# First stage of a hybrid DeltaNet and differential attention layer: two constants ahead of the first tile, the others behind tiles of x, four PSUM banks for the transposed tiles

## The chip, the cores and the metric

The kernel runs on all 8 NeuronCores of one Trainium2 chip. Each core computes 256 of the 2048 output rows and nothing is exchanged between cores: core c gets the tokens up to the end of its own rows, padded with zeros in front to 2048, and computes keys, values and the recurrence over all of them. The metric is device time in microseconds of the slowest core.

## The reference, cut to what matters

```
h    = rmsnorm(x, norm_w)                       # x (2048, 1024)
proj = h @ w_in                                 # q k v z of group A, b, a; q k v z of group B
qkv  = silu(causal_conv(gq gk gv))              # depthwise, 4 taps
beta = sigmoid(gb);  g = -exp(a_log) * softplus(ga + dt_bias)
o_a  = chunk_gated_delta_rule(l2norm(gq), l2norm(gk), gv, g, beta)     # 4 heads x 128
o_b  = softmax differential attention, causal, ALiBi                   # 4 heads, q/k 2 x 64, v 128
o_a  = rmsnorm(o_a) * silu(gz);  o_b = rmsnorm(o_b) * (1 - lam_init) * silu(dz)
x    = x + concat(o_a, o_b) @ w_out
out  = rmsnorm(x, final_norm_w)
```

## The kernel before

**Tiling.** The 2048 tokens of a core are 16 tiles of 128 tokens. A weight group is 1024 x 128 (a head and one of its eight kinds), split into a high and a low fp16 part; four groups stand in SBUF, all loaded through one staging buffer, wst. Projections go in blocks of 512 tokens and are cut into pieces (four for a whole block, six wide matmuls or the same work in narrow ones each).

**The first stage.** Each tile of x goes through these steps, and in the order lists each has a name:

- xq: SyncE (SP, which issues all DMAs) loads tile i of x into one of four buffers of SC; ScalarE squares it with a running sum; GpSimd turns the sum into the inverse root (L1681, L1683).
- xa: VectorE multiplies tile, inverse root and norm row (nwrow, kept in kd) into xn, two buffers in vb (L1375).
- xb: TensorE transposes the tile in two halves of four 128 x 128 blocks (L799) into two PSUM banks, TB. ScalarE copies each half to fp16, xTh (L1044). VectorE subtracts that from the bank into xTl (L1383) and counts x_lo once, after the second half.
- ba: TensorE multiplies the tile with the 8 columns of b and a (L812 to L815); it waits for x_lo of this tile.

The b/a weights are split first (wbah on ScalarE, wbal on VectorE). ScalarE, VectorE, TensorE and GpSimd all begin by waiting for the eight constants of const_in: ident, the norm row, wba, a_log, dt_bias, headc, cw and tri.

**What sets the order.** schedule() gives every step a position, turn[i] for tile i, and each engine executes its list sorted by position, strictly in order. Two parts of these lists matter here. TensorE has xb 0, ba 0, xb 1, ba 1, xb 2, ba 2, xb 3, ba 3, then the pieces of the first projection with xb 4, ba 4, xb 5 and so on between them; ba of a tile always stands before xb of the next. ScalarE has xq 0, xq 1, xq 2, xb 0, w 0 (high part of weight group 0), xq 3, xb 1, xq 4, xb 2, w 1, xq 5, xb 3, xq 6, xb 4, w 2, xq 7, xb 5. SP has xq 0, xq 1, xq 2, wl 0 (load of weight group 0), xq 3, xq 4, wl 1, xq 5, xq 6, wl 2, xq 7, xq 8, wl 3, xq 9 to xq 15, and then nothing until the gates. SP's load of tile i waits until tile i - 4 is normalised, and a weight load until the low part of the group before is made.

Thirteen late constants (masks, level, diag, keys, norm rows, the lambda rows) are issued right behind tile 5 (L654). The gates, after ba 15, need them, and so do the scores of the attention (keys, diag). After the first stage the same banks TB serve other transposes, and the banks ZB serve the gates and the solve of the DeltaNet chunks.

Of the kernel before, what the change touches and what calls it, by code (L numbers as in the profile page):

```python
# [21 lines left out]
ALU = mybir.AluOpType  # L22
# [4 lines left out]
P = 128  # L27
L = 2048
D = 1024
H = 4  # L30
KT = D // P
NT = L // P
# [3 lines left out]
GC = 4  # L36
# [13 lines left out]
W_SCALE = 256.0  # L50
# [229 lines left out]
SCHEDULE = [step for _, _, step in PLACED]  # L280
# [44 lines left out]
PJ_PLACES = {key: (b, n) for b in range(2) for n, key in enumerate(PJ_BANKS[b])}  # L325
TURN_UNITS = {}
for _step in SCHEDULE:
    if _step[0] == "xb":
        for _half in range(2):
            TURN_UNITS["xb", _step[1], _half] = len(TURN_UNITS)  # L330
    elif _step[0] in ("gates", "tv", "tk", "oq", "pt", "ota", "otb"):
        TURN_UNITS[_step] = len(TURN_UNITS)
TURN_KEYS = list(TURN_UNITS)
SQ_UNITS = number(("gram", "y"))
# [39 lines left out]
def build(nc, x_d, w_d, wba_d, conv_d, wout, norm_w, a_log, dt_bias, gdn_norm_w, lambda_q1, lambda_k1, lambda_q2,  # L374
# [3 lines left out]
    with ctx:  # L378
# [3 lines left out]
        def sem(name):  # L382
            return ctx.enter_context(nc.semaphore(name))


        xTh = sb("xTh", [P, KT, L], F16)
        xTl = sb("xTl", [P, KT, L], F16)
# [40 lines left out]
        ident = sb("ident", [P, P])  # L428
        tri = sb("tri", [P, P])
# [6 lines left out]
        keys = sb("keys", [P, L])  # L436
        diag = sb("diag", [P, OT, P])
# [50 lines left out]

        const_in, late_in, ones_set = sem("const_in"), sem("late_in"), sem("ones_set")
        x_in = [sem(f"x_in{u}") for u in range(4)]  # L490
# [4 lines left out]
        pj = [sem("pj0"), sem("pj1")]  # L495
        turned = [sem("turned0"), sem("turned1")]
        sq_mm, z_mm = sem("sq_mm"), sem("z_mm")
# [51 lines left out]
        def turn_freed(key):  # L549

            if key[0] == "xb":
                return x_lo, key[1] + 1
            if key[0] == "gates":
                return g_act, 5
            if key[0] in ("ota", "otb"):
                return f_lo, turned_unit(*key)
            if key[0] in ("tv", "tk"):
                return {"tv": vb_s, "tk": kd_s}[key[0]], NG * key[1] + key[2] + 1
            if key[0] == "oq":
                return q_sq, key[1] + 1  # L560
            return pt_lo, NG * (OT * key[1] + key[2]) + key[3] + 1
# [24 lines left out]
        def turn_bank(key):  # L586
            n = TURN_UNITS[key]
            return TB[n % 2], turned[n % 2], n // 2 + 1

        def turn_wait(pe, key):  # L590

            n = TURN_UNITS[key]
            if n >= 2:
                pe.wait_ge(*turn_freed(TURN_KEYS[n - 2]))

# [27 lines left out]
        TUZ = 2 * LEVELS - 1  # L623
        CONST, LATE = 8, 13
        heads = lambda a: a.rearrange("p (h n) -> p h n", h=H)
# [4 lines left out]
        def _(sp):  # L630
            sp.dma_start(xs[:, 0, :], x_d[0:P, :]).then_inc(x_in[0], 16)
            for dst, src in ((ident[:], c_ident), (nwrow, norm_w.to_broadcast([P, D])), (wba, wba_d),
                             (alog, a_log.to_broadcast([P, H])), (dtb, dt_bias.to_broadcast([P, H])),
                             (headc[:], c_head), (cw[:], conv_d), (tri[:], c_tri)):
                sp.dma_start(dst, src).then_inc(const_in, 16)

            late = [(after[:], c_after), (upto[:], c_upto), (block_[:], c_block), (id16[:], c_id16),
                    (level_f, c_level), (diag[:], c_diag), (keys[:], c_keys),
                    (gnw[:], gdn_norm_w.to_broadcast([P, P])), (dnw[:], diff_norm_w.to_broadcast([P, P]))]
# [4 lines left out]
            for kind, *a in ORDER["sync"]:  # L644
                if kind == "xq":
# [5 lines left out]
                    sp.dma_start(xs[:, i % 4, :], x_d[i * P:(i + 1) * P, :]).then_inc(x_in[i % 4], 16)  # L651
                    if i == 5:
                        for dst, src in late:
                            sp.dma_start(dst, src).then_inc(late_in, 16)  # L654
                elif kind == "wl":
                    (w,) = a
# [34 lines left out]
                elif kind == "tput":  # L691
                    h, half = a
# [68 lines left out]
        def _(pe):  # L761
            pe.wait_ge(const_in, 16 * CONST)
            pe.wait_ge(ones_set, 1)
# [26 lines left out]
            for kind, *a in ORDER["tensor"]:  # L790
# [11 lines left out]
                elif kind == "ba":  # L802

                    (i,) = a
                    if i == 0:
                        pe.wait_ge(ba_split, 1)
                    pe.wait_ge(x_lo, i + 1)
                    rows, first = slice(i * P, (i + 1) * P), i * 4 * H
# [18 lines left out]
                elif kind == "conv":  # L827
                    h, j, p = a
                    key = (kind, h, j)
                    if j < 2 * NG:  # L830
                        tb, w = j % NG, WEIGHT_AT[h, W_K if j < NG else W_V]
                        if h == 0 and p == 0:

                            pe.wait_ge(x_lo, GC * (tb + 1))
                        project(key, p, PIECES["conv"], w, wide(key, w, slice(tb * BLK, (tb + 1) * BLK), BLK))
                    else:
                        w = WEIGHT_AT[h, W_Q]
                        project(key, p, PIECES["q"], w, wide(key, w, slice(L - OWN - HALO, L), OWN + HALO))
# [203 lines left out]
        def _(act):  # L1042
            def a_(out_, in_, func=ACT.Copy, **kw):
                return nc.scalar.activation(out_, in_, func, **kw)  # L1044

            act.wait_ge(const_in, 16 * CONST)
            act.wait_ge(ones_set, 1)
            a_(wbah, wba, scale=W_SCALE).then_inc(ba_hi, 1)

            for kind, *a in ORDER["scalar"]:  # L1050
# [6 lines left out]
                elif kind == "xb":  # L1057
                    (i,) = a
                    for half in range(2):
                        src, done, n = turn_bank(("xb", i, half))  # L1060
                        act.wait_ge(done, n)
                        a_(xTh[:, 4 * half:4 * half + 4, i * P:(i + 1) * P],
                           src[:].rearrange("p (k n) -> p k n", k=4)).then_inc(x_hi, 1)
                elif kind == "w":
                    (w,) = a
# [221 lines left out]
        def _(dve):  # L1287
            dve.memset(zeros[:], 0.0)
            dve.memset(nhalf[:], -0.5)
            dve.memset(ones[:], 1.0).then_inc(ones_set, 1)  # L1290
            dve.wait_ge(const_in, 16 * CONST)
            dve.wait_ge(ba_hi, 1)
            dve.scalar_tensor_tensor(out=wbal, in0=wba, scalar=W_SCALE, in1=wbah, op0=ALU.mult,
                                     op1=ALU.subtract).then_inc(ba_split, 1)

# [72 lines left out]
            for kind, *a in ORDER["vector"]:  # L1368
# [8 lines left out]
                elif kind == "xb":  # L1377
                    (i,) = a
                    for half in range(2):
                        src = turn_bank(("xb", i, half))[0]  # L1380
                        at = (slice(None), slice(4 * half, 4 * half + 4), slice(i * P, (i + 1) * P))
                        dve.wait_ge(x_hi, 2 * i + half + 1)
                        op = dve.tensor_tensor(xTl[at], src[:].rearrange("p (k n) -> p k n", k=4), xTh[at],  # L1383
                                               ALU.subtract)
                    op.then_inc(x_lo, 1)
                elif kind == "w_low":
# [171 lines left out]
                elif kind == "sc":  # L1558
# [4 lines left out]
                    dve.wait_ge(done, value)  # L1563
                    dve.wait_ge(late_in, 16 * LATE)

# [110 lines left out]
        def _(pool):  # L1676
            pool.wait_ge(ones_set, 1)
            pool.wait_ge(const_in, 16 * CONST)

# [155 lines left out]
```

## Time and profile before

| | us |
|---|---|
| median of 3 runs | 896.57 |
| lowest and highest run | 892.29, 900.69 |
| profiled execution: span of the slowest core | 889.3 |
| spans of the 8 cores | 880.0 to 889.3 |

The span is from the first to the last instruction. For the profiled execution the page gives its span and no time of its own; the runs' times contain what lies around the span, and their median is 7.3 us above it. In the rows further down PE is TensorE's matmul side, PEld its weight loads, DVE VectorE, ACT ScalarE, POOL GpSimd and SPq the queue of SyncE.

### The profile page before, as it was taken

To read this page: it belongs to the slowest core of one execution; us is meant where nothing else is said; L and a number is where in the kernel's file an instruction comes from. 1 tells how busy PE (TensorE), PEld (TensorE's weight loads), DVE (VectorE), ACT (ScalarE), POOL (GpSimd) and SP (SyncE) were. 2 spreads that over 40 slices of the span, in tenths; PEclk is the share of its full clock that TensorE was granted. 3 is DMA by queue.
4 is the path that set the end of the run, shared out by engine and by line. 5 is a ranking of instruction groups with operands and counts; after the bars stand their busy time and mean duration, and the time that the engine had idled before them with its cause. 6 is when DMAs were issued, how large, how long until landed. Compare 5 with 4: busy or idle time off the path is not lost. (4 is left out here: it accounts for less than half of the span.)

```text
span 889.3 us, 16236 instructions; the slowest of 8 cores (880.0 to 889.3 us)
## 1 busy us (share of the span) xinstructions
PE 736.8 (83%) x6093; PEld 543.2 (61%) x6093; DVE 526.8 (59%) x1209; ACT 348.5 (39%) x766; POOL 229.8 (26%) x472
## 2 busy tenths in 40 slices
PE   1588858897698987989889988999899788897684
PEld 1355635576665643879657545898666458895551
DVE  2476654647678556456577556465885464466724
ACT  3364342334445322334353333353543323254511
POOL 2122025261211354311121627111205371102011
PEclk9989969989999998999999999999999999999998
DMA  5632021212201103012010121030100221012301
GB/s 174 232 127 72 1 61 53 49 50 63 63 25 29 30 23 82 25 60 67 4 50 15 27 56 61 31 97 1 53 15 16 64 70 37 1 51 94 106 25 47
DMA packets 46076, 49.05 MB, mean 55 GB/s; under 512 B 28912, under 2 KB 33712, under 8 KB 45872
## 3 DMA queue, kind: packets, MB, share of 16 engines
q1 hardware_dynamic: 46000, 48.02, 18.1%
q8 instruction: 49, 0.80, 0.4%
q14 instruction: 27, 0.22, 0.1%
HBM read 40.90 MB, written 7.11 MB: 54 GB/s over the span
## 5 line engine op out<-in xcount | busy, mean ns | idle before, releaser
L786 PE MATMUL bank<-xTh,W 128*128 128x512 f16 (+2 forms) x896 | 286.1, 375 | 2.5 <-ACT raw L1044 2.2
L786 PE MATMUL bank<-xTl,W 128*128 128x512 f16 (+2 forms) x448 | 168.3, 376 | 0.0
L786 PEld LDWEIGHTS bank<-xTh,W 128*128 128x128 f16 x896 | 90.3, 101 | 84.9 <-issue 14.8
L786 PE MATMUL bank<-W,xTh 128*128 128x128 f16 x1280 | 116.1, 220 | 2.0 <-DVE W L1297 1.2
L786 PE MATMUL bank<-W,xTl 128*128 128x128 f16 x640 | 112.0, 220 | 0.0
L786 PEld LDWEIGHTS bank<-W,xTh 128*128 128x128 f16 x1280 | 101.9, 99 | 4.2 <-DVE W L1297 1.4
L1741 POOL TENSOR_TENSOR TU<-TC,block 128x512 f32<-128x512 f32 x32 | 46.1, 1465 | 148.4 <-PE bank L958 131.7
L1509 DVE COPY_PREDICATED TU<-level,bank 128x512 f32<-128x512 uint8 x64 | 45.1, 726 | 38.6 <-PE bank L926 38.5
L786 PEld LDWEIGHTS bank<-xTl,W 128*128 128x128 f16 x448 | 45.0, 100 | 32.9 <-issue 3.7
L908 PE MATMUL bank<-TU,A 128*128 128x128 f32 x384 | 57.1, 296 | 9.6 <-POOL TU L1741 5.2
L908 PEld LDWEIGHTS bank<-TU,A 128*128 128x128 f32 x384 | 53.1, 209 | 16.2 <-POOL TU L1741 7.5
L786 PEld LDWEIGHTS bank<-W,xTl 128*128 128x128 f16 x640 | 63.0, 98 | 0.0
L1570 DVE CUSTOM_DVE_ANT_0 SC<-bank,keys 128x512 f32<-128x512 f32 x64 | 40.8, 638 | 32.5 <-PE bank L982 31.7
L1044 ACT ACTIVATE Ys<-bank 128x512 f32<-128x512 f32 x48 | 28.6, 596 | 74.3 <-PE bank L908 74.3
L1297 DVE SCALAR_TENSOR_TENSOR kkv<-bank,kkv 64x512 f16<-64x512 f32 (+1 forms) x48 | 33.1, 689 | 39.2 <-ACT kkv L1044 38.6
L1297 DVE SCALAR_TENSOR_TENSOR W<-wst,W 128x512 f16<-128x512 f32 x64 | 46.1, 728 | 12.7 <-ACT W L1044 12.2
L924 PE MATMUL bank<-TU,Ys 128*128 128x128 f32 x256 | 50.3, 278 | 0.0
L926 PE MATMUL bank<-Ys,TU 128*128 128x128 f32 x256 | 49.9, 277 | 0.0
L1044 ACT ACTIVATE kkv<-bank 64x512 f16<-64x512 f32 (+1 forms) x48 | 28.4, 592 | 52.3 <-PE bank L786 51.8
L1420 DVE SCALAR_TENSOR_TENSOR Cv<-raw,cw,Cv 128x512 f32<-128x512 f32 x48 | 47.8, 996 | 1.4
L1044 ACT ACTIVATE raw<-bank 128x512 f32<-128x512 f32 (+1 forms) x36 | 20.7, 574 | 65.8 <-PE bank L786 65.7
L1044 ACT ACTIVATE vn<-bank 128x128 f32<-128x128 f32 x64 | 17.8, 278 | 68.9 <-PE bank L958 68.7
(211 smaller groups left out, 1439.1 us busy)
## 6 DMA issues: line engine op xcount, KB each, us to landing
wst<-in_w SPq DMA_DIRECT2D x32, 512.0 KB, 3.6
SC<-in_x SPq DMA_DIRECT2D x16, 512.0 KB, 5.7
A<-g_scr SPq DMA_DIRECT2D x16, 256.0 KB, 4.1
a_scr<-A SPq DMA_DIRECT2D x16, 256.0 KB, 2.2
wst<-in_w_out SPq DMA_DIRECT2D x8, 512.0 KB, 3.3
keys<-in_c_keys SPq DMA_DIRECT2D x1, 1024.0 KB, 8.1
A<-a_scr SPq DMA_DIRECT2D x64, 8.0 KB
TC<-t_scr SPq DMA_DIRECT2D x16, 64.0 KB, 4.1
```

Source lines behind the costliest of these rows:

```text
L786: mm = pe.matmul(dst, lhs, rhs, start=start, stop=stop)
L908: mm = pe.matmul(SQ[:, c * P:(c + 1) * P], A[:, GC * g + c, :], TU[:, g % 2, 1, c, :], start=True, stop=True)
L924: pe.matmul(ZB[half][:, c * P:(c + 1) * P], Ys[:, 2 * half + c, :], T_[:, 2 * half + c, :], start=True, stop=True)
L926: mm = pe.matmul(ZB[half][:, (2 + c) * P:(3 + c) * P], T_[:, 2 * half + c, :], Ys[:, 2 * half + c, :], start=True, stop=True)
L1044: return nc.scalar.activation(out_, in_, func, **kw)
L1297: return dve.scalar_tensor_tensor(out=dst, in0=src, scalar=scale, in1=hi, op0=ALU.mult, op1=ALU.subtract)
L1420: op = dve.scalar_tensor_tensor(out=dst, in0=src, scalar=tap_w, in1=dst, op0=ALU.mult, op1=ALU.add)
L1509: op = dve.copy_predicated(TU[:, g % 2, :, cs, :], level[:, v, :, :][:, :, None, :].to_broadcast([P, 2, 2, P]), ZB[half][:].rearrange("p ( ...
L1570: dve.tensor_tensor_reduce(SC[:, m, cols], src[:, 0:front * P], keys[:, cols], 1.0, -3e38, ALU.add, ALU.max, sm[:, at + b:at + b + 1]).the ...
L1741: op = pool.tensor_tensor(TU[:, g % 2, side, :, :].rearrange("p c (b j) -> p c b j", b=NB), rows, mask, ALU.mult)
```

## The change

Three things are changed in the first stage. The norm row and ident are loaded right behind tile 0 and are the only constants that TensorE and VectorE wait for; the six others come behind tile 1, and the split of the b/a weights waits for them after tile 0. Eleven of the late constants move from behind tile 5 to behind tile 12, and keys and diag, with a semaphore of their own, behind tile 15. The transposed halves go round four banks (the two of TB and the two of ZB), each counted as freed by itself.

```diff
-        for _half in range(2):
-            TURN_UNITS["xb", _step[1], _half] = len(TURN_UNITS)
...
+TURN_BANKS = [[], [], [], []]
+        if step[0] == "xb":
+            for half in range(2):
+                TURN_BANKS[(2 * step[1] + half) % 4].append(("xb", step[1], half))
+        elif step[0] in ("gates", "tv", "tk", "oq", "pt", "ota", "otb"):
+            TURN_BANKS[other].append(step)
+            other = 1 - other
...
             if key[0] == "xb":
-                return x_lo, key[1] + 1
+                return x_lo, 2 * key[1] + key[2] + 1
...
-            n = TURN_UNITS[key]
-            return TB[n % 2], turned[n % 2], n // 2 + 1
+            b, n = TURN_PLACES[key]
+            return (TB[b] if b < 2 else ZB[b - 2]), turned[b], n + 1
...
             sp.dma_start(xs[:, 0, :], x_d[0:P, :]).then_inc(x_in[0], 16)
-            for dst, src in ((ident[:], c_ident), (nwrow, norm_w.to_broadcast([P, D])), (wba, wba_d),
-                             (alog, a_log.to_broadcast([P, H])), (dtb, dt_bias.to_broadcast([P, H])),
-                             (headc[:], c_head), (cw[:], conv_d), (tri[:], c_tri)):
-                sp.dma_start(dst, src).then_inc(const_in, 16)
+            for dst, src in ((nwrow, norm_w.to_broadcast([P, D])), (ident[:], c_ident)):
+                sp.dma_start(dst, src).then_inc(pre_in, 16)
...
                     sp.dma_start(xs[:, i % 4, :], x_d[i * P:(i + 1) * P, :]).then_inc(x_in[i % 4], 16)
-                    if i == 5:
+                    if i == 1:
+                        for dst, src in const:
+                            sp.dma_start(dst, src).then_inc(const_in, 16)
+                    if i == NT - 4:
                         for dst, src in late:
                             sp.dma_start(dst, src).then_inc(late_in, 16)
+                    if i == NT - 1:
+                        for dst, src in ((keys[:], c_keys), (diag[:], c_diag)):
+                            sp.dma_start(dst, src).then_inc(keys_in, 16)
...
-            pe.wait_ge(const_in, 16 * CONST)
+            pe.wait_ge(pre_in, 16 * PRE)
...
-                    pe.wait_ge(x_lo, i + 1)
+                    pe.wait_ge(x_lo, 2 * (i + 1))
...
-            act.wait_ge(const_in, 16 * CONST)
             act.wait_ge(ones_set, 1)
-            a_(wbah, wba, scale=W_SCALE).then_inc(ba_hi, 1)
...
+                    if i == 0:
+                        act.wait_ge(const_in, 16 * CONST)
+                        a_(wbah, wba, scale=W_SCALE).then_inc(ba_hi, 1)
...
-            dve.wait_ge(const_in, 16 * CONST)
-            dve.wait_ge(ba_hi, 1)
-            dve.scalar_tensor_tensor(out=wbal, ...)
+            dve.wait_ge(pre_in, 16 * PRE)
...
-                    op.then_inc(x_lo, 1)
+                        dve.tensor_tensor(xTl[at], ..., ALU.subtract).then_inc(x_lo, 1)
+                    if i == 0:
+                        dve.wait_ge(const_in, 16 * CONST)
+                        dve.wait_ge(ba_hi, 1)
+                        dve.scalar_tensor_tensor(out=wbal, ...).then_inc(ba_split, 1)
...
-                    dve.wait_ge(late_in, 16 * LATE)
+                    dve.wait_ge(keys_in, 16 * KEYS)
...
             pool.wait_ge(ones_set, 1)
-            pool.wait_ge(const_in, 16 * CONST)
```

## Rows read from the trace of the kernel before

**Rows 1.** The page, its first line.
```profile
span 889.3 us, 16236 instructions; the slowest of 8 cores (880.0 to 889.3 us)
```
**Rows 2.** Spans and granted clocks of the cores.
```profile
core 3: 889.2 us, clock 0.957
```
**Rows 3.** Busy time by stage: us, PE, PEld, DVE, ACT, POOL, clock, DMA, GB/s.
```profile
32.00:52.00 20.00, 11.68 (x70) 6.82 (x70) 5.20 (x7) 5.17 (x9) 2.22 (x4) 0.74 0.45 161
52.00:108.00 56.00, 50.44 (x557) 34.85 (x556) 40.12 (x55) 27.50 (x54) 10.11 (x16) 1.00 0.21 75
```
**Rows 4.** Timeline, 13 to 21 us: start, duration, instruction, [idle before <-releaser].
```profile
13.23 0.26 ACT L1044 ACTIVATE A<-A 128x64 f16<-128x64 f32 x1 [10.82 <-DMA tri<-in_c_tri]
...
16.12 1.06 ACT L1044 ACTIVATE Ys<-SC 128x1024 bf16<-128x1024 f32 x1
...
17.02 1.94 PE L799 MATMUL bank<-ident,vb 128*128 128x128 f32 x8 [17.02 <-DVE vb L1375]
...
18.14 0.60 ACT L1044 ACTIVATE xTh<-bank 128x512 f16<-128x512 f32 x1 [0.88 <-PE bank L799]
```
**Rows 5.** DMAs issued, 0 to 5.9: us to landing; norm row; x2, issued 5.4.
```profile
kd<-in_norm_w SPq DMA_DIRECT2D x1, 512.0 KB, 5.4
...
SC<-in_x SPq DMA_DIRECT2D x1, 512.0 KB, 10.7
```
**Rows 6.** DMA packets of 2 to 3 us, then of 7 to 10 us.
```profile
DMA packets 80, 0.33 MB, mean 328 GB/s; under 512 B 0, under 2 KB 0, under 8 KB 80
...
DMA packets 204, 0.01 MB, mean 3 GB/s; under 512 B 204, under 2 KB 204, under 8 KB 204
```
**Rows 7.** Timeline of TensorE, 16 to 57 us.
```profile
28.52 1.95 PE L799 MATMUL bank<-ident,vb 128*128 128x128 f32 x8
...
36.98 0.63 PE L786 MATMUL bank<-xTl,W 128*128 128x512 f16 x1
...
37.89 0.38 PE L786 MATMUL bank<-xTl,W 128*128 128x512 f16 x1
38.10 0.38 PE L786 MATMUL bank<-xTh,W 128*128 128x512 f16 x1
46.81 0.20 PE L813 MATMUL bank<-A,xTh 128*128 128x16 f16 x1 [8.32 <-DVE xTl L1383]
...
47.26 0.59 PE L786 MATMUL bank<-xTh,W 128*128 128x512 f16 x1
...
49.77 1.72 PE L799 MATMUL bank<-ident,vb 128*128 128x128 f32 x8
...
55.91 1.04 PE L799 MATMUL bank<-ident,vb 128*128 128x128 f32 x8
```
**Rows 8.** Timeline of SP and ScalarE, 23 to 44 us.
```profile
23.59 0.43 SPq L654 DMA_DIRECT2D after<-in_c_after  x1
...
30.79 0.67 SPq L651 DMA_DIRECT2D SC<-in_x  x1
...
43.80 1.06 ACT L1044 ACTIVATE Ys<-SC 128x1024 bf16<-128x1024 f32 x1 [12.70 <-DMA SC<-in_x]
```
**Rows 9.** The same square, timeline of core 1.
```profile
42.66 1.06 ACT L1044 ACTIVATE Ys<-SC 128x1024 bf16<-128x1024 f32 x1 [15.05 <-DMA SC<-in_x]
```
**Rows 10.** Waits until 110 us: total, times, longest; cores 1, 3 and 7.
```profile
PE bank L813 <- DVE xTl L1383: 23.3, 14, 11.8
...
PE bank L813 <- DVE xTl L1383: 19.2, 13, 8.0
...
PE bank L813 <- DVE xTl L1383: 17.6, 13, 6.3
```
**Rows 11.** Timeline, load of tile 12 and square of tile 13.
```profile
61.64 0.33 SPq L651 DMA_DIRECT2D SC<-in_x  x1
...
83.03 1.04 ACT L1044 ACTIVATE Ys<-SC 128x1024 bf16<-128x1024 f32 x1
```
**Rows 12.** Timeline of VectorE, 106 to 108 us.
```profile
106.84 0.55 DVE L1311 CAST level<-TU 128x768 uint8<-128x768 f32 x1
```

More of the change, by code:

```diff
@@ L325, with place_turned @@
 PJ_PLACES = {key: (b, n) for b in range(2) for n, key in enumerate(PJ_BANKS[b])}
-TURN_UNITS = {}
-for _step in SCHEDULE:
-    if _step[0] == "xb":
-        for _half in range(2):
-            TURN_UNITS["xb", _step[1], _half] = len(TURN_UNITS)
-    elif _step[0] in ("gates", "tv", "tk", "oq", "pt", "ota", "otb"):
-        TURN_UNITS[_step] = len(TURN_UNITS)
-TURN_KEYS = list(TURN_UNITS)
+TURN_BANKS = [[], [], [], []]
+def place_turned():
+    other = 0
+    for step in SCHEDULE:
+        if step[0] == "xb":
[4 more added lines that the diff above has]
+            other = 1 - other
+place_turned()
+TURN_PLACES = {key: (b, n) for b in range(4) for n, key in enumerate(TURN_BANKS[b])}
 SQ_UNITS = number(("gram", "y"))
@@ L487, in build @@
         KS, TR, DS, OO = (RB[:, n * P:(n + 1) * P] for n in range(4))
-        const_in, late_in, ones_set = sem("const_in"), sem("late_in"), sem("ones_set")
+        pre_in, const_in, late_in, keys_in, ones_set = [sem(n) for n in (
+            "pre_in", "const_in", "late_in", "keys_in", "ones_set")]
         x_in = [sem(f"x_in{u}") for u in range(4)]
@@ L495, in build @@
         pj = [sem("pj0"), sem("pj1")]
-        turned = [sem("turned0"), sem("turned1")]
+        turned = [sem(f"turned{b}") for b in range(4)]
         sq_mm, z_mm = sem("sq_mm"), sem("z_mm")
@@ L586, in turn_bank @@
         def turn_bank(key):
-            n = TURN_UNITS[key]
-            return TB[n % 2], turned[n % 2], n // 2 + 1
+            b, n = TURN_PLACES[key]
+            return (TB[b] if b < 2 else ZB[b - 2]), turned[b], n + 1
         def turn_wait(pe, key):
-            n = TURN_UNITS[key]
-            if n >= 2:
-                pe.wait_ge(*turn_freed(TURN_KEYS[n - 2]))
+            b, n = TURN_PLACES[key]
+            if n:
+                pe.wait_ge(*turn_freed(TURN_BANKS[b][n - 1]))
         def sq_wait(pe, key):
@@ L623, in build @@
         TUZ = 2 * LEVELS - 1
-        CONST, LATE = 8, 13
+        PRE, CONST, LATE, KEYS = 2, 6, 11, 2
         heads = lambda a: a.rearrange("p (h n) -> p h n", h=H)
@@ L631, in _ @@
             sp.dma_start(xs[:, 0, :], x_d[0:P, :]).then_inc(x_in[0], 16)
-            for dst, src in ((ident[:], c_ident), (nwrow, norm_w.to_broadcast([P, D])), (wba, wba_d),
-                             (alog, a_log.to_broadcast([P, H])), (dtb, dt_bias.to_broadcast([P, H])),
-                             (headc[:], c_head), (cw[:], conv_d), (tri[:], c_tri)):
-                sp.dma_start(dst, src).then_inc(const_in, 16)
+            for dst, src in ((nwrow, norm_w.to_broadcast([P, D])), (ident[:], c_ident)):
+                sp.dma_start(dst, src).then_inc(pre_in, 16)
+            const = [(wba, wba_d), (alog, a_log.to_broadcast([P, H])), (dtb, dt_bias.to_broadcast([P, H])),
+                     (headc[:], c_head), (cw[:], conv_d), (tri[:], c_tri)]
+            assert len(const) == CONST
             late = [(after[:], c_after), (upto[:], c_upto), (block_[:], c_block), (id16[:], c_id16),
-                    (level_f, c_level), (diag[:], c_diag), (keys[:], c_keys),
+                    (level_f, c_level),
                     (gnw[:], gdn_norm_w.to_broadcast([P, P])), (dnw[:], diff_norm_w.to_broadcast([P, P]))]
@@ L832, in _ @@
                         if h == 0 and p == 0:
-                            pe.wait_ge(x_lo, GC * (tb + 1))
+                            pe.wait_ge(x_lo, 2 * GC * (tb + 1))
                         project(key, p, PIECES["conv"], w, wide(key, w, slice(tb * BLK, (tb + 1) * BLK), BLK))
@@ L1290, in _ @@
             dve.memset(ones[:], 1.0).then_inc(ones_set, 1)
-            dve.wait_ge(const_in, 16 * CONST)
-            dve.wait_ge(ba_hi, 1)
-            dve.scalar_tensor_tensor(out=wbal, in0=wba, scalar=W_SCALE, in1=wbah, op0=ALU.mult,
-                                     op1=ALU.subtract).then_inc(ba_split, 1)
+            dve.wait_ge(pre_in, 16 * PRE)
             def lo(dst, src, scale, hi):
@@ L1382, in _ @@
                         dve.wait_ge(x_hi, 2 * i + half + 1)
-                        op = dve.tensor_tensor(xTl[at], src[:].rearrange("p (k n) -> p k n", k=4), xTh[at],
-                                               ALU.subtract)
-                    op.then_inc(x_lo, 1)
+                        dve.tensor_tensor(xTl[at], src[:].rearrange("p (k n) -> p k n", k=4), xTh[at],
+                                          ALU.subtract).then_inc(x_lo, 1)
+                    if i == 0:
+                        dve.wait_ge(const_in, 16 * CONST)
+                        dve.wait_ge(ba_hi, 1)
+                        dve.scalar_tensor_tensor(out=wbal, in0=wba, scalar=W_SCALE, in1=wbah, op0=ALU.mult,
+                                                 op1=ALU.subtract).then_inc(ba_split, 1)
                 elif kind == "w_low":
```

## The prediction

> **What bounds the kernel now.** The page gives a span of 889.3 us on the slowest core [rows 1]; core 3 has almost the same, 889.2 [rows 2]. The median of the runs shown is 896.57 us, 7.3 above the span. I take those 7.3 us as what lies around the span and leave them alone. The stage table says how the span is made up [rows 3]: from 52 to 108 us TensorE is busy for 50.4 of 56 us, so the transposed tiles are no longer what it lacks there, but from 32 to 52 us it is busy for 11.7 of 20 at a granted clock of 0.74. Every engine takes its work in a written order, and all waits behind the first stage are on semaphores, none on time. What the first 52 us lose is therefore carried to the end, and what they win arrives there nearly in full. So I read two places.
>
> *The start* [rows 4]. ScalarE waits until 13.23 us for the last constant (tri), squares tiles 0, 1 and 2, and first copies a transposed half at 18.14. Tile 0 is transposed at 17.02. The reader should see where tile 2 stands: its square starts at 16.12, and in ScalarE's order the squares of tiles 0, 1 and 2 all come ahead of the first copy.
>
> *The hole.* The six matmuls of the second piece of the first projection end with the one at 38.10, and TensorE's next work, the b/a products of tile 4, starts at 46.81 after 8.32 us of waiting for xTl [rows 7]. Its cause is two steps back: ScalarE waits 12.70 us for a load of x before its square at 43.80 [rows 8]. Counting squares, that is tile 6, issued at 30.79, because 13 late constants went in from 23.59 on, right behind tile 5. The other cores show the same: 15.05 us in core 1 [rows 9]; the longest wait of TensorE is 8.0 us in core 3, 11.8 in core 1, 6.3 in core 7 [rows 10].
>
> **The change, part by part.**
>
> *First tile behind two constants.* SP issues x0, the norm row, ident, x1, then the six other constants, x2 and the first weight. The norm row landed 5.4 us after its issue near 1.6 [rows 5], so tile 0 can be normalised near 7 us and transposed near 8.5, not at 17.02. That is 8.5 us on VectorE and TensorE, but ScalarE's copy is behind tile 2's square, and x2 has exactly the same work ahead of it in the queue as before: x0, x1, the same eight constants. It landed 10.7 us after its issue at 5.4, at 16.1 [rows 5], which is when its square starts. I take 16.1 again. The copy then follows that square, 1.06 us and some 0.1 for the read of its sum, at 17.3 instead of 18.14: **0.85 us won**. The moved split of the b/a weights, 0.26 us on ScalarE [rows 4] and a like operation on VectorE, ran under the wait for x1 before; now it stands behind tile 0's copies, of which the second wins some 0.2 more than the first, since both halves are there, and that pays for it. The b/a products of tile 0 and hence the transposes of tile 1 follow at the same distance. Bounds of this term: 0.5, if the split and a wait for the first weight group cost the rest, and 8, if x2 does not come at 16.1 (first rival).
>
> *Late constants behind tile 12, keys and diag behind tile 15.* Thirteen DMAs, each some 0.47 us of SP's time, leave the gap between tiles 5 and 6. Tile 6 then follows tile 5 by one issue, near 22.7. ScalarE reaches its square after tile 3's copies (transposed until 28.52 + 1.95 - 0.85 = 29.6 [rows 7], so some 30.2), and tile 4 is transposed behind the first piece, from 28.52 + 3.83 - 0.85 + 6 x 0.43 = 34.1, its first half due at 35. Even with the slowest load of the start, 10.7 us [rows 5], tile 6 lands at 33.4 and nobody downstream waits. The wait of 8.3 us on core 0 (8.0 on core 3) goes. What is late next is tile 4's own chain: transposed until 36.05, and from there the period of the first tiles (below) leaves 3.83 - 1.95 - 0.45 for copy and subtraction, so ready near 37.5, against the end of the second piece near 38.3 - 0.85 = 37.45. There is no margin and no loss above some tenths; I put it at nothing.
>
> *The clock.* The granted clock of 32 to 52 us has a mean of 0.74 [rows 3], and the matmul durations show the two levels. At 36.98 a 512-column matmul lasts 0.63 us (1.2 GHz), at 37.89 0.38 us and the next starts 0.21 later (2.4 GHz). After the hole TensorE is at 1.2 GHz again: the third piece runs from 47.26 to 49.77, 2.51 us, where six at 0.21 are 1.26; the eight transposes after it take 1.72 where they take 1.04 at 55.91 [rows 7]. TensorE had been fully busy before 37.89 and stays so without the hole, so both run at the upper level: 1.25 + 0.68 = **1.9 us won**. From the rows it is between 0 (it falls back anyway) and 2.2.
>
> *Where the late constants go.* On SP the other eleven now stand between tiles 12 and 13. Tile 12 was issued at 61.64 and ScalarE squared tile 13 at 83.03 [rows 11]: 21.4 us for eleven issues (5.2 us), their transfer and tile 13. In the old place it was 20.2 us from the first late issue (23.59) to the square of tile 6 (43.80) [rows 8], with keys and diag, 1152 of 2112 KB, among them. The same again, starting half a microsecond behind tile 12, still fits with 0.7 us to spare on core 0; core 1's wait was 2.35 us longer [rows 9]. So the term lies between 0 and a loss of 1.7, and with half of the bytes gone I take 0. The first use of these constants is the cast of level at 106.84 [rows 12], over 40 us after. Keys and diag come behind tile 15, where SP has nothing before the gates and the scores are far off: nothing, in the cover of an idle queue.
>
> The Trainium skill ("DMA: Bandwidth & Descriptors", section "Why small descriptors are slow (HBM only)") puts a small packet's overhead at some three cycles of the DMA engine, 27% at 256 B. An estimate by that page, at the 328 GB/s of [rows 6], has the eleven constants (960 KB) through in under 4 us, with tile 13 safe by far and the slow rival below gone; the rows of the trace speak against it, 204 packets of under 512 B in 3 us with nothing else moving [rows 6].
>
> *Four banks, freed by halves.* In TensorE's order the b/a products of a tile, which wait for both halves of its xTl, always stand before the next tile's transposes. A bank wait on the tile before was therefore met already; the period of the first tiles, 17.02 to 28.52 in three steps of 3.83 [rows 4, 7], is set by that order and not by banks. Nothing, from both sides; the two borrowed banks have no other user before the gates. Dropping the constants' wait on GpSimd: nothing, it waits for the squares.
>
> **Sum.** Core 0: 8.3 + 1.9 + 0.85 = 11.1, so 878.2; core 3: 10.8, so 878.4. The others start lower and win as much or more, or (core 7, 6.3 + 2.75) stay below. The slowest goes from 889.3 to 878.4, 10.9 us, and 896.6 becomes **885.7 us**, 1.2% less.
>
> **Rivals.** *The start wins in full.* If the trickle of 7 to 10 us [rows 6] is not the constants' own cost, x0, x1, x2, the norm row and the constants (2.3 MB) are in after 7 us of transfer at the 328 GB/s of the third microsecond [rows 6]; tile 0 is copied near 10.5, and another 7 us are won: 878.7. For it: those packets are only 0.01 MB. Against: nothing else moves meanwhile, so they block the queue. 0.09. By the page named above, small packets cannot cost this much, which is this rival's case.
>
> *Half of the hole stays.* Tile 6 comes in time but a weight load or tile 7, now close behind, holds ScalarE or VectorE at the same place: four of the 8.3 us stay, and the clock's 1.9: 885.7 + 5.9 = 891.6. Against: what stays there (weights 1 and 2, tiles 5 to 8) is 3.1 of the 5.2 MB of before, and all of it in long rows. 0.08.
>
> *Slower: the late constants stop tile 13.* Place: ScalarE's square of tile 13, ahead of copies that TensorE needs. It decides once tile 13 lands over 21.4 us after tile 12's issue. If it stalls by the old 12.70 us, TensorE, now dense, loses all of it and 1.9 at the lower clock: 14.6 against 10.9 won, so 900.3. For it: core 1's wait was 2.35 us longer and the slack is 0.7. Against: half of the bytes are gone. 0.05.
>
> **How the numbers follow.** The forecast has 0.78, its own range is 883 to 889 (start 0.5, clock 0 to 2.2, which cores end last, and the runs of before that lie 4 us around their median). Faster or slower by over 1% is 9.0 us, below 887.6 or above 905.5, about what a measurement can tell from no change. Below 887.6 lie some eight tenths of the forecast, 0.62, and the start's rival: 0.70. Above 905.5 lies what of the last rival doubles, and surprises: 0.04. The rest, 0.26, is within 1%. The range of 8 in 10 runs from 878 (the start's rival) to 892 (half of the hole).
>
> **What would show it.** Right: first copy of a transposed half on core 0 near 17.3 although tile 0 is transposed before 10; no wait of ScalarE for x over 1 us between 20 and 60; granted clock at 1.00 from 38 us on; the third piece near 38.1 instead of 47.26; the same shape from there. Wrong: a first copy before 14; a wait for x before tile 13's square; a TensorE wait on xTl over 3 us near 38.

## The result, and the profile after

The changed kernel takes **884.67 us** (median of 4 runs, 881.40 to 885.59), the kernel before 896.87 in the same comparison (892.29 to 900.69, 4 runs). The ratio is 0.9854 with a 95% interval of 0.9813 to 0.9895: 1.5% faster, between 1.0 and 1.9%. Forecast were 885.7 us and 1.2%. The direction, the place and the size are right. On core 0 two terms of the sum (start and clock) came out too small and a loss behind them was not foreseen, and the way from a span to a time holds two errors that cancel. Times and ratios from here on leave out the few runs in which the cores of a die ran some per cent longer at a lower granted clock.

The profiled run took 885.28 us. First line of its page, its row of the granted clock in 40 slices of 22 us, and two rows of the list of cores:

```profile
span 883.5 us, 16236 instructions; the slowest of 8 cores (867.8 to 883.5 us)
...
PEclk9999879998999999999999999999999999999797
```
```profile
core 0: 883.5 us, clock 0.953
...
core 3: 880.8 us, clock 0.954
```

So 1.8 us lie between the span and the time, not 7.3. The rows in the order in which the prediction used theirs follow, all of core 0. First the stage table (columns as in [rows 3]):

```profile
32.00:52.00 20.00, 18.30 (x174) 11.85 (x173) 15.95 (x23) 12.76 (x23) 3.34 (x6) 1.00 0.60 200
```

TensorE is busy for 18.3 of these 20 us instead of 11.68, at a clock of 1.00 instead of 0.74, and does 174 matmuls where it did 70. The start, in the timeline of VectorE and ScalarE:

```profile
8.39 1.28 DVE L1390 SCALAR_TENSOR_TENSOR vb<-SC,xsm,kd 128x1024 f32<-128x1024 f32 x1 [7.34 <-DMA ident<-in_c_ident]
...
15.34 1.06 ACT L1061 ACTIVATE Ys<-SC 128x1024 bf16<-128x1024 f32 x1 [4.29 <-DMA SC<-in_x]
...
16.40 1.07 ACT L1061 ACTIVATE xTh<-bank 128x512 f16<-128x512 f32 x2
...
26.99 1.06 ACT L1061 ACTIVATE Ys<-SC 128x1024 bf16<-128x1024 f32 x1 [0.31 <-DMA SC<-in_x]
```

Tile 0 is normalised at 8.39 and its transposes start at 9.82, 7.2 us before the 17.02 of [rows 4] (forecast were 8.5), but ScalarE stands 4.29 us before tile 2's square and makes its first copy of a transposed half at 16.40, right behind it. The last of these rows is the square of tile 6: its load of x, which ScalarE awaited for 12.70 us in [rows 8], now costs 0.31. In the queue's timeline tile 6 follows tile 5 directly:

```profile
21.23 0.91 SPq L662 DMA_DIRECT2D SC<-in_x  x2
...
49.17 0.43 SPq L668 DMA_DIRECT2D after<-in_c_after  x1
```

The second row is the first late constant, issued at 23.59 in [rows 8]. And TensorE, beside [rows 7]:

```profile
30.45 0.59 PE L803 MATMUL bank<-xTh,W 128*128 128x512 f16 x1
...
32.97 1.20 PE L816 MATMUL bank<-ident,vb 128*128 128x128 f32 x8
34.01 0.38 PE L803 MATMUL bank<-xTh,W 128*128 128x512 f16 x1
...
35.75 0.18 PE L830 MATMUL bank<-A,xTh 128*128 128x16 f16 x1 [0.28 <-DVE xTl L1398]
...
36.16 0.38 PE L803 MATMUL bank<-xTh,W 128*128 128x512 f16 x1
...
37.45 1.04 PE L816 MATMUL bank<-ident,vb 128*128 128x128 f32 x8
38.33 0.38 PE L803 MATMUL bank<-xTh,W 128*128 128x512 f16 x1
```

The wait for xTl before the b/a products of tile 4 is 0.28 us instead of 8.32. The third piece starts at 36.16 instead of 47.26, runs at the upper clock level (0.38 us a matmul, the next 0.21 later) until 37.45, and the eight transposes behind it take 1.04 instead of 1.72.

### The profile page after: what moved, and what is told of

It reads as the page before. It is cut to its first block and busy times, and to the rows that moved or that the text cites. A ratio compares the mean times of both kernels' runs of the same rounds, so it can differ in the third digit from the quotient of the medians.

```text
span 883.5 us, 16236 instructions; the slowest of 8 cores (867.8 to 883.5 us)
## 1 busy us (share of the span) xinstructions
PE 742.0 (84%) x6093; PEld 544.1 (62%) x6093; DVE 528.0 (60%) x1209; ACT 348.3 (39%) x766; POOL 226.9 (26%) x472
## 5 line engine op out<-in xcount | busy, mean ns | idle before, releaser
L925 PEld LDWEIGHTS bank<-TU,A 128*128 128x128 f32 x384 | 52.9, 207 | 16.2 <-POOL TU L1759 7.1
L1312 DVE SCALAR_TENSOR_TENSOR W<-wst,W 128x512 f16<-128x512 f32 x64 | 46.2, 730 | 13.8 <-ACT W L1061 13.5
L962 PE MATMUL bank<-S,Ck 128*128 128x128 f32 x120 | 26.9, 307 | 22.8 <-DVE S L1560 17.6
```

Of the source, the lines that this page charges most:

```text
L925: mm = pe.matmul(SQ[:, c * P:(c + 1) * P], A[:, GC * g + c, :], TU[:, g % 2, 1, c, :], start=True, stop=True)
L962: pe.matmul(KS, Ck[:, i * P:(i + 1) * P], S[:], start=True, stop=True).then_inc(ks_mm, 1)
L1312: return dve.scalar_tensor_tensor(out=dst, in0=src, scalar=scale, in1=hi, op0=ALU.mult, op1=ALU.subtract)
```

## Where the 11 us come from

The first stage ends, for this account, where SP stores the gates. The store of before, then of after, core 0:

```profile
116.21 0.51 SPq L663 DMA_DIRECT2D g_scr<-gcs  x1
```
```profile
105.09 0.50 SPq L680 DMA_DIRECT2D g_scr<-gcs  x1
```

That is 11.1 us. By the starts of TensorE's steps on core 0:

| step | before | after | won |
|---|---|---|---|
| start of the first piece | 32.33 | 30.45 | 1.9 |
| first and second piece with tile 4's transposes | 5.98 | 4.85 | 1.1 |
| from there to the third piece | 8.95 | 0.86 | 8.1 |
| third piece and the transposes behind it | 4.07 | 2.17 | 1.9 |
| lead at the fourth piece (51.33, 38.33) | | | 13.0 |
| from the fourth piece to the gate store | 64.88 | 66.76 | -1.9 |

Most of the 1.9 us given back has a place. Window and timeline of TensorE in after, core 0:

```profile
75.00:80.00 5.00, 5.00 (x22) 2.38 (x20) 2.87 (x5) 1.47 (x3) 0.14 (x1) 0.73 0.00 0
```
```profile
74.69 0.63 PE L803 MATMUL bank<-xTl,W 128*128 128x512 f16 x1
```

The granted clock is 0.73 there and a 512-column matmul lasts 0.63 us, as it did in the hole. Ahead of it TensorE had waited for xTl once, for 2.05 us. Core 0 of before has the same wait, 2.04 us, and no lower clock behind it. The two waits, after and then before:

```profile
73.20 0.18 PE L830 MATMUL bank<-A,xTh 128*128 128x16 f16 x1 [2.05 <-DVE xTl L1398]
```
```profile
86.03 0.18 PE L813 MATMUL bank<-A,xTh 128*128 128x16 f16 x1 [2.04 <-DVE xTl L1383]
```

But core 6 of before does show the lower clock behind it (timeline and window of core 6):

```profile
84.48 0.18 PE L813 MATMUL bank<-A,xTh 128*128 128x16 f16 x1 [2.05 <-DVE xTl L1383]
...
84.50:88.00 3.50, 3.50 (x24) 1.57 (x25) 3.39 (x5) 0.85 (x2) 0.90 (x2) 0.52 0.00 0
```

This wait of 2.04 to 2.05 us stands in every core of these runs. The clock is at its lower level for 3.4 us behind it in 2 of 8 cores of before, 3 of 8 of after, 4 of 8 when the same kernel was profiled again (e5 below) and 6 of 8 of e1. On core 0 of after it is from 74.3 to 77.7, which at half the clock is an estimated 1.7 us. So this loss is a matter of the single core as well. Whether the change makes it more frequent, and what decides it, these traces don't say.

Over the eight cores the gate store moves from a mean of 114.9 us (112.4 to 117.3) to 103.3 (101.7 to 105.6): 11.6 us, which answers to the 12.2 us between the medians.

## Experiments

Every run's table is at the end of this section; "gate store" is the mean over the eight cores of its profile, "rest" the mean of what each core's span has behind it. The first copy (of a transposed half) and the longest wait are means over the eight cores too. The kernel before takes 898.58 us in the comparison of the first four, 896.67 in that of e5 to e8 and 895.79 in that of e9 to e11; a ratio is to the kernel before in the same comparison. All 8 cores run one program with the same data flow, so eight gate stores are eight draws of the first stage.

**One part alone.** The change is three edits. e1 keeps the start and the two banks of before and moves the late constants alone:

```diff
-                    if i == 5:
+                    if i == NT - 4:
                         for dst, src in late:          # eleven
...
+                    if i == NT - 1:
+                        for dst, src in ((keys[:], c_keys), (diag[:], c_diag)):
```

> Before with the late constants alone moved (eleven behind tile 12, keys and diag behind tile 15). Theory A, the hole is the whole gain: ScalarE's wait of 12.7 us for tile 6 is gone, SP's store of the gate rows comes 10 to 11 us before its 116.2 us on core 0, the time falls by 9 to 12 us, ratio near 0.988. Rival B, the start and the banks carry much of it: the time falls by less than 7 us.

Measured: 886.76 us, ratio 0.9883 (0.985 to 0.9915). In the waits of core 0 between 22 and 60 us nothing is left that waits for x; TensorE's longest wait for xTl is 1.4:

```profile
PE bank L816 <- DVE xTl L1386: 4.8, 7, 1.4
```

The gate store comes at 104.6, 10.3 us earlier than before. This edit alone is 10.3 of the 11.6 us that the whole change wins there.

e2 is the new start alone (two constants first, six behind tile 1, late constants behind tile 5 as before):

```diff
-            for dst, src in ((ident[:], c_ident), (nwrow, ...), (wba, wba_d), ...):
-                sp.dma_start(dst, src).then_inc(const_in, 16)
+            for dst, src in ((nwrow, norm_w.to_broadcast([P, D])), (ident[:], c_ident)):
+                sp.dma_start(dst, src).then_inc(pre_in, 16)
...
+                    if i == 1:
+                        for dst, src in const:
+                            sp.dma_start(dst, src).then_inc(const_in, 16)
```

> Before with the start alone changed (norm row and ident first, six constants behind tile 1, split of the b/a weights after tile 0); late constants behind tile 5 and two banks as before. Theory A: tile 2's square still starts when x2 lands, 15 to 16 us, the first copy is 1 to 2 us earlier, and the hole waits on a load, whose end hardly moves: the time falls by 0 to 2 us, ratio 0.998 to 1. Rival B: 4 us or more.

Measured: 895.35 us, ratio 0.9974 (0.9944 to 1.0003). The gate store wins 0.7 us, less than the cores lie apart. The hole stands as it was (waits of core 0, 22 to 60 us: total, times, longest):

```profile
ACT Ys L1049 <- DMA SC<-in_x: 15.5, 1, 15.5
```

e3 is the four banks with their halves freed singly, and nothing else:

```diff
-                return x_lo, key[1] + 1
+                return x_lo, 2 * key[1] + key[2] + 1
...
-            return TB[n % 2], turned[n % 2], n // 2 + 1
+            b, n = TURN_PLACES[key]
+            return (TB[b] if b < 2 else ZB[b - 2]), turned[b], n + 1
```

> Before with four banks for the transposed halves, each freed by itself, and nothing else. Theory A: no bank wait was ever the last one, every row of the first stage stays as it is, ratio 1.000 within its interval. Rival B: the period of the first tiles falls from 3.8 to below 3.5 us and the time by 2 us or more.

Measured: 898.83 us, ratio 0.9999 (0.997 to 1.0029); gate store 115.5, 0.6 later and within the spread of the cores. The load of x holds ScalarE and ScalarE's copies hold TensorE, as before:

```profile
ACT Ys L1053 <- DMA SC<-in_x: 15.5, 2, 15.3
PE bank L822 <- DVE xTl L1392: 13.9, 4, 10.8
```

The three parts make 10.3 + 0.7 - 0.6 = 10.4 us at the gate store, all together 11.6. Each is a difference of two means of eight cores that lie 4 to 9 us apart, so within their spread they add.

**The change again**, e5, on one chip with e6 to e8, to have a second draw:

> The changed kernel once more, beside the next one, so that the two are compared on one chip. Ratio to before 0.985 to 0.988; if the ratio is the same as that of the late constants alone (0.988) within its interval, the start gives at most its 1 to 2 us.

Measured: 886.17 us, ratio 0.9866 (0.9812 to 0.992); gate store 103.4, span 881.9, time of the profiled run 883.72. Again 1.8 us around the span.

**What in the late constants makes the hole.** The late constants are 13 DMAs: keys and diag (1152 of 2112 KB, in rows of 8 KB and 1 KB), five more matrices (704 KB), and six short rows that are broadcast to 128 partitions (256 KB in packets of 256 or 512 B). e4 moves keys and diag alone (behind tile 15); e10 moves the six short rows alone (behind tile 12):

```diff
-                    (level_f, c_level), (diag[:], c_diag), (keys[:], c_keys),     # e4
+                    (level_f, c_level),
...
+                    if i == NT - 4:                                               # e10
+                        for dst, src in short:
+                            sp.dma_start(dst, src).then_inc(short_in, 16)
```

> Before with only keys and diag (1152 of the 2112 KB) moved behind tile 15; the eleven others, with all the short rows, stay behind tile 5. If bytes make the hole, ScalarE's wait for tile 6 falls from 12.7 us to some 6 or 7; if the short rows make it, it stays above 9; if keys alone clog the queue it goes under 3.

> Before with only the six broadcast rows (gnw, dnw and the four lambda rows, 256 KB in 768 packets of 256 and 512 B) moved from behind tile 5 to behind tile 12; keys, diag and five masks (1856 KB) stay. By bytes the wait of ScalarE for tile 6 on core 0 falls from 12.7 us by an eighth of its transfer, to some 11; if short packets cost as in the start, 512 or more at some 70 a microsecond, it falls by 5 us or more, to 5 to 8.

Measured: e4 894.29 us, e10 895.78, one run each. Core 0's waits for the load of x, e4, then e10:

```profile
ACT Ys L1047 <- DMA SC<-in_x: 11.6, 1, 11.6
```
```profile
ACT Ys L1047 <- DMA SC<-in_x: 5.3, 2, 5.2
```

Over the cores the longest wait falls from 12.7 us to 7.5 in e4 (3.5 to 11.6) and to 6.3 in e10 (5.0 to 8.1). So 256 KB in short rows made half of the hole, 6.4 us, and 1152 KB in long rows 5.2, which with this spread is not clearly less. The gate store follows: 6.2 us won by e4, 7.3 by e10, where all thirteen give 10.3. In before, e4 and e10 it comes later than in e1 by 10.3, 4.2 and 3.0 us, which is 2.4 to 3.3 us less than the wait is long: so much is absorbed downstream. Core 0 of e4 shows how little one core says: there keys and diag seem to cost 1.1 us, and by the marks set for core 0 the short rows would have made the hole alone.

Neither run tells whether the six rows are slow for being short or for being broadcast. The matrices after, upto and block come in packets of 512 B too, and they are not slow. The packets of core 0 while they pass in e10 (24 to 25 us), and while the lambda rows pass in after (56 to 58 us):

```profile
DMA packets 515, 0.37 MB, mean 368 GB/s; under 512 B 60, under 2 KB 486, under 8 KB 515
...
DMA packets 265, 0.07 MB, mean 36 GB/s; under 512 B 237, under 2 KB 264, under 8 KB 265
```

The first is one microsecond at 368 GB/s, the second two at a tenth of that.

**The short rows at the start.** e9 puts two more copies of the 16-byte rows alog and dtb among the constants that come behind tile 1, into unused columns:

```diff
+                     (rest[:, 392:396], a_log.to_broadcast([P, H])), (rest[:, 396:400], dt_bias.to_broadcast([P, H])),
```

> The changed kernel with a_log and dt_bias (128 rows of 16 B each) loaded twice, the second time into unused columns: 256 more short packets ahead of tile 2 and 4 KB more. Theory A, short rows pass at some 70 a microsecond and block what is behind them: tile 2 and the first copy come 3 to 4 us later than in the changed kernel (16.4 us on core 0), the gate store 2 to 4 us later. Rival C, the trickle is a fixed pause of the start: first copy within 1 us of 16.4.

Measured: 885.54 us, one run. The timeline of core 0:

```profile
16.61 1.06 ACT L1062 ACTIVATE Ys<-SC 128x1024 bf16<-128x1024 f32 x1 [6.15 <-DMA SC<-in_x]
17.67 1.06 ACT L1062 ACTIVATE xTh<-bank 128x512 f16<-128x512 f32 x2
```

and the packets of core 3, the slowest, from 9 to 13 us (it first copies at 19.34):

```profile
DMA packets 346, 0.01 MB, mean 3 GB/s; under 512 B 345, under 2 KB 345, under 8 KB 346
```

346 packets in 4 us, and that core's queue moves nothing else meanwhile: 3 GB/s, the same trickle as in [rows 6]. The mean first copy comes 1.9 us later than in after, for 4 KB more. That is less than the 3 to 4 us that I had expected, and it is not even: cores 2, 4 and 6 copy first at 13.4 to 15.2 us, the five others at 17.7 to 19.7. What divides them stays open.

**The order of the start.** e7 sends x2 ahead of the six constants:

```diff
-                    if i == 1:
+                    if i == 2:
                         for dst, src in const:
```

> The changed kernel with the six constants behind tile 2 instead of tile 1. Theory A: tile 2 lands by 12 us, the first copy starts at 12 to 13.5 us, but the split of the b/a weights waits for the last constant at 14 to 16 us and the first weight group still lands behind all of them near 17, so the time falls by 0 to 1.5 us against the changed kernel. Rival C: the first copy stays near 16.4.

Measured: 883.02 us, ratio 0.9841 (0.9771 to 0.991). Core 0, and core 5, the slowest:

```profile
12.59 1.24 ACT L1061 ACTIVATE xTh<-bank 128x512 f16<-128x512 f32 x2
```
```profile
15.72 0.26 ACT L1061 ACTIVATE A<-A 128x64 f16<-128x64 f32 x1 [2.21 <-DMA tri<-in_c_tri]
```

And core 0 again, the high part of weight group 0:

```profile
14.77 1.06 ACT L1061 ACTIVATE W<-wst 128x1024 f16<-128x1024 f32 x1 [0.78 <-DMA wst<-in_w]
```

The mean first copy moves from 15.16 us to 12.56: this is what the six constants ahead of x2 cost. Only 1.8 us of it reach the gate store, because ScalarE now waits behind tile 0's copies: in all eight cores for the first weight group, 0.4 to 1.1 us, and in three of them (4, 5 and 6) for tri before the split of the b/a weights, 0.5 to 2.2 us. After has neither wait there.

e6 takes five of the six constants out of the start (only wba stays behind tile 1; the rest come behind tile 6), and e11 puts them behind tile 4 with weight group 1's cast one step later:

```diff
+                    if i == 1:
+                        sp.dma_start(wba, wba_d).then_inc(wba_in, 16)
+                    if i == 6:                      # e11: i == 4
                         for dst, src in const:
```

> The changed kernel, but only wba stays behind tile 1; a_log, dt_bias, headc, cw and tri go behind tile 6. Theory A, the short constant rows block the queue ahead of tile 2: tile 2 lands near 10, the first copy starts at 11 to 12.5 us instead of 16.4, all of the first stage moves up by 4 to 5.5 us, the gate store on core 0 comes at 100 us instead of 105, ratio to before 0.979 to 0.982. Rival C, tile 2's landing has another cause: first copy stays near 16.4, ratio as the changed kernel. Rival D, the rows block tiles 7 and 8 in the new place: first copy early, but a wait of ScalarE for x of over 2 us near 25 to 35 us takes it back.

> The changed kernel with a_log, dt_bias, headc, cw and tri behind tile 4, where the queue is idle, and weight group 1's split one tile later in the order. Against the version with these behind tile 6: no wait of ScalarE for a weight over 0.5 us before 30 us, gate store on core 0 at 100 to 102 us (105.1 in the changed kernel), ratio to before 0.978 to 0.983. If the start's gain doesn't reach the end, the ratio is that of the changed kernel, 0.985 to 0.988.

Measured: e6 884.02 us, 0.9842 (0.9781 to 0.9904); e11 884.70, 0.9893 (0.985 to 0.9936). Both copy first near 13 (core 0 of e6 below), 2.1 us before after, where e6 was expected to win 4 to 5.5, and their gate stores come 1.7 and 1.3 us before that of after. In e6 four cores then wait for a weight load, 0.5 to 1.9 us. Core 0, and core 4:

```profile
12.80 1.06 ACT L1064 ACTIVATE xTh<-bank 128x512 f16<-128x512 f32 x2
```
```profile
24.07 1.06 ACT L1064 ACTIVATE W<-wst 128x1024 f16<-128x1024 f32 x1 [1.86 <-DMA wst<-in_w]
```

e11 takes that wait away in all cores and wins nothing by it beside e6 at the gate store. Its time is that of after, and its expected ratio of 0.978 to 0.983 missed.

**Where the late constants may stand.** e8 sends keys and diag behind tile 12 too, so that all thirteen stand between tiles 12 and 13. That gives the slower rival back the bytes that the prediction had counted against it.

```diff
-                    if i == NT - 1:
+                    if i == NT - 4:
                         for dst, src in ((keys[:], c_keys), (diag[:], c_diag)):
```

> The changed kernel with all 13 late constants, keys and diag too (2112 KB), between tiles 12 and 13. Square of tile 13 on core 0 is at 70.2 us now, tile 13 issued at 54.4. With the 20.2 us that the thirteen took behind tile 5 it lands near 70 to 71: theory A says a wait of ScalarE for x of 0 to 2 us there and a ratio to before of 0.985 to 0.990; the slow rival says a wait of over 5 us and a ratio above 0.992.

Measured: 882.45 us, ratio 0.9825 (0.9769 to 0.988). ScalarE's square of tile 13 on core 0, in after and in e8:

```profile
70.21 1.04 ACT L1061 ACTIVATE Ys<-SC 128x1024 bf16<-128x1024 f32 x1
```
```profile
69.25 1.04 ACT L1061 ACTIVATE Ys<-SC 128x1024 bf16<-128x1024 f32 x1
```

Neither row has a wait ahead of it, and no core of any run shows one for x between 60 and 90 us. In this place all thirteen cost no wait, but on core 1 of e8 only just. Its load of tile 13 is issued at 53.85 (us to landing below) and so lands at 68.3, and its square starts at 68.48:

```profile
SC<-in_x SPq DMA_DIRECT2D x1, 512.0 KB, 14.5
...
68.48 1.04 ACT L1061 ACTIVATE Ys<-SC 128x1024 bf16<-128x1024 f32 x1
```

Over the cores tile 13 lands 0.2 to 5.6 us before its square in e8, and 6 to 10 us before it in after, with eleven.

| kernel | first copy | longest wait for x, 22 to 60 | gate store | rest | time |
|---|---|---|---|---|---|
| before | 16.3 | 12.7 | 114.9 | 770.0 | 896.87 |
| e3 banks | 16.1 | 13.8 | 115.5 | 775.0 | 898.83 |
| e2 start | 15.4 | 13.1 | 114.3 | 773.4 | 895.35 |
| e4 keys, diag | 15.7 | 7.5 | 108.8 | 771.6 | 894.29 |
| e10 short rows | 16.2 | 6.3 | 107.6 | 772.2 | 895.78 |
| e1 late constants | 15.7 | 0.1 | 104.6 | 771.5 | 886.76 |
| after | 15.2 | 0.3 | 103.3 | 773.0 | 884.67 |
| e5 after again | 15.1 | 0.3 | 103.4 | 771.6 | 886.17 |
| e9 short rows twice | 17.1 | 0.1 | 105.3 | 772.6 | 885.54 |
| e8 keys at 12 | 15.1 | 0.5 | 103.5 | 773.5 | 882.45 |
| e11 rest at 4 | 13.1 | 1.2 | 102.1 | 775.0 | 884.70 |
| e6 rest at 6 | 13.1 | 0.2 | 101.6 | 772.2 | 884.02 |
| e7 x2 first | 12.6 | 0.1 | 101.6 | 772.7 | 883.02 |

## Why the prediction came out, point by point

**The hole** (8.3 us): right. It measured 8.1 on core 0. Its cause is the one named, the late constants behind tile 5: e1 takes the wait for x away and e2 and e3 leave it. Tile 4's own chain, which the prediction named as late next and put at nothing, held with 0.28 us of waiting left. That those constants hold the queue by their rows more than by their bytes the prediction had read from [rows 6]; e10 bears it out for the broadcast rows. The Trainium skill ("DMA: Bandwidth & Descriptors", section "Why small descriptors are slow (HBM only)") puts the overhead at 27% for a packet of 256 B. By that page the 256 KB would take an estimated 1 us at 328 GB/s. They cost 6.4, and the measurement decides.

**The clock** (1.9 us): the third piece and its transposes won 1.9. The bound of 2.2 was too low: another 1.1 us came earlier, in the first two pieces, whose second half ran at the upper level after 33 us of the trace, where before the 0.63 us matmuls lasted to 36.98 [rows 7]. The step "granted clock at 1.00 from 38 us on" missed: on core 0 it is 0.73 from 75 to 80, and most of the 1.9 us of lead goes there. As the same wait has the same effect in 2 of 8 cores of before, this too is in part the draw of one core. "The same shape from there" missed with it. That the sum (11.1) is what the gate store of core 0 shows (11.1) is therefore partly luck: +1.0 at the start and +1.1 in the first pieces against -0.2 in the hole and -1.9 behind.

**The start** (0.85 us): the mechanism was right and the size too small. The first copy does hang on tile 2's square, though the transposes of tile 0 start before 10 us, and not on the constants. The step that failed on core 0 is "I take 16.1 again": x2 came at 15.34. On core 0 the term measured 1.9 at the first piece. Most of this is the draw of one core: in e1, whose start is that of before, core 0 copied first at 14.73 instead of 18.14. Over eight cores the square of tile 2 starts at 14.3 us before and at 14.1 after, so there the step held. The first copy wins 1.1 us (16.26 to 15.16), because it no longer waits for the transposes behind that square, and e2 has 0.8. Both lie near the forecast; to read the term from core 0's row alone was the weak point.

**Late constants between tiles 12 and 13** (0, at most 1.7): right. In after the first of them is issued at 49.17 and tile 13 behind the last, at 54.41, the first of the three issues of this row of SP's queue; it lands 8.0 us later, at 62.4, and is squared at 70.21, without a wait (timeline, and us to landing of the first of the three):

```profile
54.41 9.04 SPq L662 DMA_DIRECT2D SC<-in_x  x3
...
SC<-in_x SPq DMA_DIRECT2D x1, 512.0 KB, 8.0
```

From the first late issue to the landing of tile 13 it is 13.2 us with eleven, where the prediction had taken the 20.2 of the old place [rows 8]. So the price was too high and the margin on core 0 not 0.7 us but 7.8. With all thirteen, in e8, it is 15.4 us on core 0 and 20.9 on core 1, which has 0.2 us left: there the 20.2 were about right. The upper bound, a loss of 1.7, was not reached in any core.

**Four banks, dropped waits** (0): right by e3, 0.9999.

**From the span to the time** (7.3 us): wrong. 885.28 - 883.5 = 1.8, and 883.72 - 881.9 = 1.8 in e5. The runs whose times are known have 1.7 to 1.9 us there. The profiled execution of before was thus one of about 891 us, below the lowest of its four runs, and the 7.3 us were mostly its distance from the median. The second error runs the other way. The forecast had the slowest core of after at 878.4, and it was at 883.5. Core 0 won its 11.1 us until the gate store, but the rest of its span was 778.4 us instead of 773.1; core 3's 779.0 instead of 773.2. In e5, the same kernel in another run, core 0's rest is 773.4. So those 5 us are no work of the change. On core 0 most of them lie at the very end. Issue of the last group of loads and the window from there to the end, before, then after:

```profile
831.16 0.81 SPq L750 DMA_DIRECT2D A<-in_x  x2
...
831.20:889.30 58.10, 38.43 (x226) 22.74 (x225) 26.17 (x60) 13.86 (x37) 4.45 (x14) 0.91 0.12 46
```
```profile
820.74 0.81 SPq L767 DMA_DIRECT2D A<-in_x  x2
...
820.70:883.50 62.80, 43.60 (x227) 25.19 (x225) 26.21 (x58) 13.86 (x37) 4.43 (x14) 0.83 0.11 42
```

For the same work it takes 58.1 us before and 62.8 after, with TensorE busy 5.2 us longer at a granted clock of 0.83 instead of 0.91. On core 3 that stretch is nearly the same, 58.3 and 59.0 us, and its loss stands further ahead. The slowest of eight cores is picked among such draws, and two errors of 5 us met to give 885.7. The median itself moved by 12.2, 1.3 more than the 10.9 forecast.

**The rivals.** *The start in full* fell: the first copy came at 16.40, not 10.5. e7 shows that without the six constants ahead of x2 only 2.6 us are there to win at the copy, 1.8 at the gates, not 7. *Half of the hole stays* fell: 0.3 us are left. *The late constants stop tile 13* fell, even in e8, there by 0.2 us on one core.

The marks of the prediction, on core 0: first copy near 17.3 (16.40), no wait of ScalarE for x over 1 us between 20 and 60 (0.31), third piece near 38.1 (36.16); clock at 1.00 from 38 us on: missed.

## What to carry to other kernels

Look behind which load a batch of constants stands, not only at how many bytes it has: here a load behind thirteen of them cost 12.7 us of waiting, while the same thirteen, seven tiles later, cost none. Where engines run in a written order, a wait taken out of the start can arrive at the end nearly in full: of the 12.7 us here 10.3 did. Take a time that depends on a transfer from all cores, not from one row, and set a profile's span against its own run's time before calling the difference overhead.

## What the runs showed of the hardware

Short broadcast rows were far dearer than their bytes. Six of them, 256 KB, held the load behind them for 6.4 us; 1152 KB in long rows for 5.2. Packets under 512 B went at 68 a microsecond for the whole core in [rows 6] (204 in 3 us) and at 86 in core 3 of e9, at 3 GB/s, and at some 120 while the lambda rows, 256 B each, passed in after (237 in 2 us, 36 GB/s). Long rows moved at 328 GB/s, and the 512 B rows of three matrices in e10 passed in a microsecond of 368 GB/s. Which of the two, the length of a row or its being read 128 times, makes it slow is open.

The part of the span behind the gate store differs from run to run and core to core by more than e6, e7, e8 or e11 move the first stage: over the 104 traces of cores it has a mean of 772.6 us and a standard deviation of 4.4, with a correlation of -0.72 to the core's mean granted clock (some -5 us for each 0.01 more). What sets the clock a core is granted in a run none of these experiments touches. It is why e6, e7 and e8, with medians 2 to 4 us below e5's, can't be called faster than the change: e5's interval holds all their ratios.
